# Part of the modulation moved from TensorE to VectorE, and one convolution tap of 33 FFN blocks computed by ScalarE and added by an accumulating transfer

**Profiler page.** The page is one execution under the profiler, slowest core; times in us unless marked ns, Lnnn a source line. Parts: engine busy times, 40 slices in busy tenths (PEclk is TensorE's granted clock), DMA queues, the critical chain, the costliest instruction groups (busy, mean ns, idle before and its releaser), DMA issues.

```text
span 1411.7 us, 17689 instructions; the slowest of 8 cores (1405.8 to 1411.7 us)
## 1 busy us (share of the span) xinstructions
PE 1227.4 (87%) x5826; PEld 558.5 (40%) x5826; DVE 1061.5 (75%) x825; ACT 625.3 (44%) x820; POOL 194.2 (14%) x336
## 2 busy tenths in 40 slices
PE   4769999979898996899978877898779999985898
PEld 0444333434343442344534433355334444432343
DVE  0259999327888888735545999999999999999422
ACT  1462323369899998314554563323233323332010
POOL 1012222000000000201113441111010111100000
PEclk9889999999999998899998998999999999998999
DMA  9926754412333242893434437685343343431122
GB/s 237 329 73 148 173 164 93 121 29 56 89 84 86 80 117 77 171 218 114 140 135 77 125 80 130 116 145 99 45 76 75 75 105 75 93 72 23 45 90 90
DMA packets 58905, 154.22 MB, mean 109 GB/s; under 512 B 6576, under 2 KB 8000, under 8 KB 56768
## 3 DMA queue, kind: packets, MB, share of 16 engines
q0 software_dynamic: 27680, 49.82, 24.0%
q1 hardware_dynamic: 31136, 103.27, 21.6%
HBM read 169.30 MB, written 33.56 MB: 144 GB/s over the span
## 4 chain that ended last, share of the span: by engine, by line
PE 57%; issue 17%; ACT 10%; DVE 9%; DMA 5%; SPq 0%; POOL 0%; ACTq 0%; DVEq 0%; POOLq 0%
PE psum L392 13%; PE psum L700 12%; PE psum L677 6%; DVE arena L1254 6%; PE psum L692 6%; PE psum L428 4%; PE psum L544 3%; DMA arena<-t1S 3%; PE psum L659 2%; ACT arena L1006 2%; PE psum L564 2%; PE psum L575 2%; PE psum L649 2%; PE psum L555 2%; ACT arena L917 1%
## 5 line engine op out<-in xcount | busy, mean ns | idle before, releaser
L1254 DVE SCALAR_TENSOR_TENSOR arena<-arena 128x1024 f32<-128x1024 f32 x384 | 464.5, 1283 | 12.5 <-ACT arena L1026 12.0
L392 PE MATMUL psum<-arena 128*128 128x512 bf16 x1024 | 241.8, 388 | 8.0 <-ACT arena L938 5.9
L677 PE MATMUL psum<-arena 128*128 128x512 bf16 x768 | 190.8, 406 | 52.4 <-ACT arena L1017 52.4
L692 PE MATMUL psum<-arena 128*128 128x512 bf16 x768 | 177.7, 385 | 16.1 <-DVE arena L1266 16.0
L700 PE MATMUL psum<-arena 128*128 128x512 bf16 x768 | 168.5, 379 | 1.6 <-DVE arena L1266 1.6
L392 PEld LDWEIGHTS psum<-arena 128*128 128x128 bf16 x1024 | 100.1, 100 | 135.0 <-issue 29.2
L677 PEld LDWEIGHTS psum<-arena 128*128 128x128 bf16 x768 | 77.4, 103 | 157.9 <-issue 84.1
L1031 ACT ACTIVATE arena<-arena 128x1024 f32<-128x1024 f32 x48 | 50.8, 1058 | 178.5 <-DVE arena L1254 178.5
L1026 ACT ACTIVATE arena<-arena 128x1024 f32<-128x1024 f32 x48 | 59.5, 1240 | 136.8 <-DVE arena L1266 136.7
L692 PEld LDWEIGHTS psum<-arena 128*128 128x128 bf16 x768 | 72.7, 99 | 101.7 <-issue 23.2
L700 PEld LDWEIGHTS psum<-arena 128*128 128x128 bf16 x768 | 75.0, 98 | 92.5 <-issue 2.1
(11 more groups left out here) (121 smaller groups left out, 1572.9 us busy)
## 6 DMA issues: line engine op xcount, KB each, us to landing
arena<-wup POOLq DMA_DIRECT2D x96, 256.0 KB, 4.8
arena<-wmod SPq DMA_DIRECT2D x40, 512.0 KB, 10.1
arena<-xtok SPq DMA_DIRECT2D x32, 512.0 KB, 13.6
arena<-win POOLq DMA_DIRECT2D x40, 256.0 KB, 5.4
gelS<-arena SPq DMA_DIRECT2D x8, 1024.0 KB, 7.7
arena<-gelS SPq DMA_DIRECT2D x8, 1024.0 KB, 4.8
t1S<-arena SPq DMA_DIRECT2D x32, 256.0 KB, 2.0
arena<-t1S SPq DMA_DIRECT2D x32, 256.0 KB, 4.6
```

Source lines behind the costliest of these rows:

```text
L392: i = e.matmul(out, wt[:, k * 128:(k + 1) * 128], src[:, k, :], start=k == 0, stop=k == 7)
L677: m = e.matmul(rows(out, 128), wgb[u % 3][:, k * 128:(k + 1) * 128], hf4[:, t0 + 4 * p:t0 + 4 * p + 4, k, :], start=k == 0, stop=k == 7)
L692: m = e.matmul(rows(out, 128), wub[u % 3][:, k * 128:(k + 1) * 128], hf4[:, t0 + 4 * p:t0 + 4 * p + 4, k, :], start=k == 0, stop=k == 7)
L1254: e.scalar_tensor_tensor(out=acc3s[u % 3], in0=gp3s[u % 3][:, dy:dy + 16, dx:dx + 64], scalar=V("ffn_conv_w", t * 24 + j), in1=acc3s[u % 3 ...
```

**Old kernel.**

- time, median of three runs: 1413.85 us (1412.58 to 1414.42)
- profiled execution: 1413.19 us, span of its slowest core 1411.7 us
- TensorE, VectorE, ScalarE busy over the span: 87%, 75%, 44%
- 130 to 260 us (pooling stage): TensorE 130.00 us busy, VectorE 115.20 us
- 260 to 480 us (recurrence stage): TensorE 196.05 us, VectorE 151.36 us, ScalarE 180.06 us
- 940 to 1000 us (FFN, no down product): TensorE 51.66 us, VectorE 60.00 us, granted clock 0.94
- 1060 to 1120 us (FFN with down product): TensorE 60.00 us, VectorE 56.40 us, granted clock 1.00
- 1240 to 1300 us (FFN, down product of the first half done): TensorE 43.81 us, VectorE 59.27 us, granted clock 0.93
- taps on VectorE (L1254): 753.2 to 1317.5 us, 384 of them
- FFN on the chain of waits: TensorE alone from 1051.24 us, the first block with down product near it; last block's up half at 1316.35 us; then 83.05 us of down products
- tap zero on ScalarE (L1026), starts at: 990.52, 1001.22, 1011.92 us (10.70 us apart); 1240 ns each; GELU (L1031) 1058 ns each

**Task.**

```
sh1, sc1, ga1, sh2, sc2, ga2 = split(silu(c) @ w_mod + b_mod, 6)     # 6 x 1024 for each batch element
hx = rmsnorm(x, g_pre_mix) * (1 + sc1) + sh1                         # 2048 tokens x 1024; 256 context tokens likewise
z = h @ w_in  ->  u_pool, u_lru, u_gate, g_pool, g_lru               # 1024 channels each
y_pool = pooling mixer over a 32 x 64 grid, windows 2, 4, 8, 16
y_lru = (scan forwards + scan backwards) * gelu(u_gate)
m = sigmoid(g_pool) * (y_pool @ w_proj_pool) + sigmoid(g_lru) * (y_lru @ w_proj_lru)
x = x + ga1 * rmsnorm(m @ w_out, g_post_mix)

def conv_ffn(h):                                                     # h: 2048 x 1024, w_up: 1024 x 6144
    g, u = split(h @ w_up, 2)
    g = depthwise_conv_3x3(g as 32 x 64 grid, ffn_conv_w) + ffn_conv_b      # nine taps
    return (gelu(g) * u) @ w_down                                    # w_down: 3072 x 1024
x = x + ga2 * rmsnorm(conv_ffn(rmsnorm(x, g_pre_ffn) * (1 + sc2) + sh2), g_post_ffn)
```

**Patch.** Four things change. (1) Four of the six later quarters of the modulation, outputs 3072 to 5119, leave TensorE: their weights are stored transposed, and in the recurrence stage VectorE multiplies each 128 x 1024 tile by the broadcast conditioning row and sums along the row, up to three tiles for each channel block n. One projection (zg 6) moves from the pooling stage to behind the first convolution, and zu(1) into the first channel block. (2) In 33 of the 48 FFN blocks (the list DT) tap 8 leaves VectorE: ScalarE multiplies the shifted image by the tap's weight into one buffer, prod, and a transfer on GpSimd's queue adds that buffer to the block's sums before tap 1. From block 9 on the sums rotate over four buffers instead of three. (3) The down product of the first 1024 tokens is spread over u = 26 to 46; the residual of that half is stored to the output itself, VectorE makes scale and gain in one operation from PSUM, and an accumulating transfer adds that to the output. (4) The order of the work on ScalarE and VectorE within a block changes with it.

```diff
+        acc4 = acc + [xt[0]]
+        prod = xt[1]
+
+        def sums_of(u):
+            return acc4[u % 3 if u < 9 else (u - 9) % 4]
...
-        aslot = [a0, spare + a0[0:24 - NSP]]
+
+        PAIRS = [0, 2, 4, 6, 8, 11, 13, 15, 17]
+        a0_lo = arena[:, 36 * 256:56 * 256].bitcast(BF16).rearrange("p (k n) -> p k n", n=1024)
+        a0_hi = arena[:, 68 * 256:94 * 256].bitcast(BF16).rearrange("p (k n) -> p k n", n=1024)
+
+        def a_out(u):
+
+            if u < 24:
+                return rows(a0[u], 512)
+            if u < 24 + NSP:
+                return rows(spare[u - 24], 512)
+            k = PAIRS[u - 24 - NSP]
+            return a0_lo[:, k:k + 2, 0:512] if k < 10 else a0_hi[:, k - 11:k - 9, 0:512]
+
+        def a_in(i, k):
+
+            if i < 8:
+                return a0[k][:, 128 * i:128 * i + 128]
+            if k < NSP:
+                return spare[k][:, 128 * (i - 8):128 * (i - 8) + 128]
+            return a0[PAIRS[k - NSP] + (i - 8) // 4][:, 128 * (i % 4):128 * (i % 4) + 128]
...
+        NCH = (4, 5)
+        COND = [[24, 25, 26], [27, 28, 29], [30, 31, 32], [33, 34, 35], [36, 37], [38, 39], [], []]
 
         MIXAT = {0: 0, 1: 1, 3: 2, 4: 3, 6: 4, 7: 5, 9: 6, 10: 7, 11: 8, 13: 9}
         TRAT = {m + 3: i for m, i in MIXAT.items() if m < 13}
 
         def obuf(i):
             return 1 if i > 8 and i % 2 else 0
+
+
+        DT = [u for u in range(12, 48) if u >= 21 or u % 3]
+
+        DNAT = {26 + 22 * p // 16: (p // 2, p % 2) for p in range(16)}
+        DONE = {u + 1: i for u, (i, hh) in DNAT.items() if hh}
+
+        def last_tap(u):
+            return 7 if u in DT else 8
...
             project_pool("u", 3, R4)
             e.wait_ge(*d_poolw[0])
             pool_mix(3)
-            mods(6)
             project_pool("u", 4, R4)
-            mod_columns(6)
             project_pool("zg", 4, R4)
-            mods(7)
             project_pool("u", 5, R4)
-            mod_columns(7)
             pool_mix(2)
             project_pool("zg", 5, R4)
-            mods(8)
             project_pool("u", 6, R4)
-            mod_columns(8)
-            project_pool("zg", 6, R4)
-            mods(9)
+            project_pool("zg", 7, R4)
             project_pool("u", 7, R4)
-            mod_columns(9)
             pool_mix(1)
-            project_pool("zg", 7, R4)
...
             zu(0)
             conv(0)
-            zu(1)
+            project_pool("zg", 6, R4)
             for n in N8:
...
+                if n == 0:
+                    zu(1)
...
             def tap0(u):
                 j = u % 24
-                if u > 2:
+                if u > 12:
+                    e.wait_ge(*s_a[u - 4])
+                elif u == 12:
+                    e.wait_ge(*s_xn2[15])
+                    e.wait_ge(*d_x1[0].last)
+                elif u > 2:
                     e.wait_ge(*s_a[u - 3])
                 elif u == 0:
                     e.wait_ge(*s_m.last)
                 e.wait_ge(*s_gp[u, 1])
-                e.activation(out=acc3s[u % 3], in_=gp3s[u % 3][:, 0:16, 0:64], func=AF.Identity, bias=V("ffn_conv_b", j),
+                e.activation(out=rows(sums_of(u), 64), in_=gp3s[u % 3][:, 0:16, 0:64], func=AF.Identity, bias=V("ffn_conv_b", j),
                              scale=V("ffn_conv_w", j)).then_inc(*s_tap0.tick(u))
 
+            def product8(u):
+
+                if u == DT[0]:
+                    e.wait_ge(*s_xn2[13])
+                    e.wait_ge(*d_x1[1].last)
+                else:
+                    e.wait_ge(*d_tap[DT[DT.index(u) - 1]])
+                e.wait_ge(*s_gp[u, 1])
+                e.activation(out=rows(prod, 64), in_=gp3s[u % 3][:, 2:18, 2:66], func=AF.Identity,
+                             scale=V("ffn_conv_w", 192 + u % 24)).then_inc(*s_prod.tick(u))
+
             def gelu(u):
-                e.wait_ge(*s_tap[u, 8])
-                e.activation(out=acc[u % 3], in_=acc[u % 3], func=AF.Gelu_apprx_tanh).then_inc(*s_gelu.tick(u))
+                e.wait_ge(*s_tap[u, last_tap(u)])
+                e.activation(out=sums_of(u), in_=sums_of(u), func=AF.Gelu_apprx_tanh).then_inc(*s_gelu.tick(u))
 
             for j in N16:
                 sig2(j)
...
             tap0(0)
             gate(1)
             for u in range(49):
-                v = u - 28
                 if 1 <= u < 7:
                     square1(9 + u)
-                if 0 <= v < 16 and v % 2 == 0:
-                    square3(v // 2)
-                if u < 47:
+                if u in DONE:
+                    square3(DONE[u])
+                if u < 11:
                     tap0(u + 1)
                 if 1 <= u < 7:
                     square2(9 + u)
...
                 if u == 20:
                     e.wait_ge(pe_done, full["mod", 47])
                     e.activation(out=modx[:, 40:48], in_=ps[5][:, 0:16:2], func=AF.Identity).then_inc(*s_modA.tick("ga2"))
-                if u:
+                if u < 10:
+                    if u:
+                        gelu(u - 1)
+                    gate(u + 2)
+                else:
+                    if u < 46:
+                        gate(u + 2)
+                        if u + 2 in DT:
+                            product8(u + 2)
                     gelu(u - 1)
-                if u < 46:
-                    gate(u + 2)
+                    if u < 46:
+                        tap0(u + 2)
...
+            def modulate(n, j):
+
+                if j < len(COND[n]):
+                    i = COND[n][j]
+                    e.wait_ge(*d_wm2[i % 2][i])
+                    e.scalar_tensor_tensor(out=wm2[i % 2], in0=wm2[i % 2], scalar=1.0, in1=sx, op0=ALU.mult, op1=ALU.mult,
+                                           accum_out=modx[:, i:i + 1]).then_inc(*s_cond.tick(i))
+
             cast_in(0)
+            e.wait_ge(*s_silu[1])
             for n in N8:
                 sums(n, 0)
                 if n:
...
                 if n:
                     gated(n - 1)
                 pregate(n, 1)
+                modulate(n, 0)
                 sums(n, 2)
-                if n == 1:
-                    e.wait_ge(*s_modA[9])
+                if n == 6:
+                    e.wait_ge(*s_cond.last)
+                    e.wait_ge(*s_modA[5])
                     e.tensor_tensor(out=modx[:, 16:40], in0=modx[:, 16:40], in1=V("b_mod", 16, 24), op=ALU.add).then_inc(*s_der.tick("bx2"))
                     e.wait_ge(*s_der["bx2"])
                     e.tensor_scalar(out=GG1, in0=modx[:, 16:24], scalar1=0.5, scalar2=None, op0=ALU.mult).then_inc(*s_der.tick("GG1h"))
                     e.wait_ge(*s_der["GG1h"])
                     e.tensor_tensor(out=GG1, in0=GG1, in1=V("g_post_mix", 0, 8), op=ALU.mult).then_inc(*s_der.tick("GG1"))
                     e.scalar_tensor_tensor(out=A2, in0=modx[:, 32:40], scalar=1.0, in1=V("g_pre_ffn", 0, 8), op0=ALU.add, op1=ALU.mult).then_inc(*s_der.tick("A2"))
+                modulate(n, 1)
                 if n < 7:
                     cast_in(n + 1)
                 if n < 6:
                     diag(e, n + 2)
+                modulate(n, 2)
                 scaled_in(n, 0)
...
+            def gained(i):
+
+                e.wait_ge(*s_rs3[i, 1])
+                if i:
+                    e.wait_ge(*d_add[i - 1])
+                else:
+                    e.wait_ge(*d_gg[1])
+                e.wait_ge(pe_done, full["dn", i, 1])
+                e.scalar_tensor_tensor(out=yd[0], in0=psum[:, 3072:4096], scalar=rs[:, 32 + i:33 + i], in1=GGb,
+                                       op0=ALU.mult, op1=ALU.mult).then_inc(*s_o.tick((i, 0)))
...
             for u in range(50):
-                v = u - 28
                 for q in R4:
+                    if 1 <= u <= 48 and 5 + q <= last_tap(u - 1):
+                        tap(u - 1, 5 + q)
+                    if q == 3 and u > 1:
+                        product(u - 2)
                     if u < 48:
                         tap(u, 1 + q)
-                    if 1 <= u <= 48:
-                        tap(u - 1, 5 + q)
                     if q == 1:
-                        if u > 1:
-                            product(u - 2)
                         if 1 <= u < 7:
                             gain1(9 + u)
                             resid1(9 + u)
-                        if 0 <= v < 16 and v % 2 == 0:
-                            gain2(v // 2)
-                            resid2(v // 2)
+                        if u in DONE:
+                            gained(DONE[u])
...
+            def add_tap(u):
+                e.wait_ge(*s_tap0[u])
+                e.wait_ge(*s_prod[u])
+                e.dma_start(out=sums_of(u), in_=prod, accum_op=ALU.add).then_inc(*d_tap.tick(u))
+
+            def add_out(i):
+
+                e.wait_ge(*s_o[i, 0])
+                e.wait_ge(*d_x1[i % 3][i])
+                e.dma_start(out=out_d[128 * i:128 * i + 128, :], in_=yd[0], accum_op=ALU.add).then_inc(*d_add.tick(i))
...
             load_wg(3)
```

(118 more changed lines are left out.)

63 lines of the change are left out of this document (28 added, 35 removed).

**Predicted.** VectorE was taken to pace the first 26 FFN blocks and TensorE to bound those from 26 on. The terms -16 + 9 - 13 - 25 = -45 us, with 4 us allowed for stalls, gave 1373 us, between 1345 and 1405 us.

**Effect.** The edit cost 2.3% of the run time.

The changed kernel takes 1446.03 us in the median, where the kernel before took 1414.13 us in the same comparison: 1.023 times as long, 95% interval 1.0216 to 1.0244. The change makes the kernel 2.3% slower.

What follows compares the result with a forecast made beforehand.

Steps and rivals of the forecast that it cites:

- -16 us in the pooling stage: Pooling stage: four modulation quarters (32 us) leave TensorE, but VectorE, 115 of 130 us busy, can give only 16 us.
- +9 us in the recurrence stage: Recurrence stage: VectorE's 16 extra multiply-and-sum operations at 1.2 us, some in its waits, some waiting for weights: +9 us.
- -13 us in the first 26 blocks of the FFN: First 26 FFN blocks: VectorE sets the pace at 10.7 us; eleven lose a 1.2 us tap, 13 us.
- TensorE bounds blocks 26 to 47, so 25 us go: FFN from block 26: TensorE needs 240 us where 265 us pass, VectorE would need 219 us; 25 us go.
- the loop through its one source buffer: FFN: product, GELU, tap zero and accumulating transfer (landing 6 us) loop in about 10.5 us, under TensorE's 10.9 us average.
- The way to the slower side that I named: FFN: accumulation takes 9 us among weight loads, loop 13.5 us for 27 blocks, time 1450 us; chance of slower 0.10.

**Why the forecast was wrong.**

I forecast 1373 us, 41 us less than before: -16 us in the pooling stage, +9 us in the recurrence stage, -13 us in the first 26 blocks of the FFN, -25 us in the last 22, and 4 us of stalls. Measured were 1446.0 us, 32 us more.

**The main cause.** The change moves VectorE's product of block u - 2 (the GELU's result times the up half) from the second quarter of a block's taps to the fourth: behind two or three more taps of 1.2 us each, and behind the gains, which used to follow it. This made the kernel slower. With that product alone put back, the changed kernel took 1383.8 us instead of 1446.0 us; with that product alone moved in the old kernel, it took 1512.6 us instead of 1414.3 us. The product frees a sums buffer, for which ScalarE's tap zero waits, and a pair of banks of PSUM (the memory that TensorE writes to), for which TensorE's next up half waits.

**Blocks 1 to 6 had no term in the sum.** I priced the first 26 blocks at VectorE's 10.7 us with eleven taps off, and gave the diff's reordering no term at all. The first six blocks also carry the last tiles of the merge stage (tiles that VectorE gains and scales and TensorE transposes). There tap zero waits for the product, and behind tap zero in ScalarE's queue stand the square, then GpSimd's row scale, VectorE's scaling, the transposes and the next tile's square. With the product late, VectorE waits 2.39 us for the row scale and 3.98 us for the square in block 1, and about as long in the others up to block 4, and the six take 110.8 us instead of 82.6 us. With the product back they took 81.1 us.

**"TensorE bounds blocks 26 to 47, so 25 us go" failed, by 49 us.** I added up each engine's work, 240 us of TensorE against 219 us of VectorE, took the larger, and set it against 265 us before (from 1051 to 1316 us). Measured from product 25 to product 47 were 279.5 us, against 255.7 us before. Adding up work presumes that the engines can run apart. Here the up half of a block waits for a product, the down product comes behind the up half in TensorE's queue, and VectorE waits for that down product before its gain, with the next product behind the gain. With the product late this ring closes at every finished down product: VectorE stood 57.5 us in 8 waits before the gains, TensorE 38.5 us in 13 waits for products. TensorE's busy time of 240.0 us and these 38.5 us make nearly the whole stretch. With the product back it was busy 229.5 us and waited 19.3 us, and the stretch took 249.0 us.

Of the 30.5 us between these two kernels, 19 us are thus TensorE's waits. Most of the rest is the clock after them: the 352 matmuls of the up halves took 94.1 us with the product late and 83.8 us with it back, and the mean granted clock of the stretch was 0.94 and 0.97. That the busy time of the changed kernel equals my 240 us is chance, for I had reckoned with full clock.

With the product back the term still fell short: 6.7 us were won instead of 25 us. VectorE was busy 246.2 of 255.7 us in this stretch before and TensorE 231.5 us, so VectorE was the fuller one over the whole of it, not TensorE. And the gain in one operation needs GpSimd's row scale, which the old first step of the gain did not: VectorE still waited 26.2 us before the 8 gains, where the old first step had waited 7.0 us.

The Trainium skill, in Perfetto Trace Analysis, section Sequencer Loop, describes an engine's sequencer as reading the next instruction, queueing it, and the instruction then waiting for its semaphores. The trace agrees: a product whose up half and GELU had ended by 1183.8 us began at 1195.05 us, behind a gain that waited 7.92 us. What reading the queue order would have told me is which instruction stands behind which wait; the sums of work can't show it.

**The accumulating transfer was priced rightly.** I gave its landing 6 us and the loop through its one source buffer 10.5 us; the landing was 4.9 us in the changed kernel, and blocks without tap 8 ran at 9.7 us. It was not quite hidden: VectorE waited 6.2 us in 3 times and ScalarE 14.2 us in 8 times for it. The way to the slower side that I named, a transfer of 9 us among the weight loads and with it a loop of 13.5 us a block, gave 1450 us, close to the 1446 us measured, but its mechanism is refuted. With the transfers taken out of the changed kernel it took 1476.8 us, 31 us more; with the product in place they are worth 23 us (1383.8 against 1406.8 us). The agreement of that number is chance. The Trainium skill, in DMA: Bandwidth & Descriptors, section SWDGE vs HWDGE vs iDMA, says that an accumulating transfer can only be issued from GpSimd; all 33 stand on GpSimd's queue here, beside the weight loads.

**The stages before the FFN.** I forecast -16 us in the pooling stage and +9 us in the recurrence stage. Measured: the first gate came 29.0 us earlier and the recurrence took 7.3 us more. The second term was close. The first was too small by nearly half because I took only what VectorE's passes could give, and they gave that: first and last pass began 168.3 us apart before (103.4 and 271.7 us) and 156.1 us after (100.1 and 256.2 us), 12 us less, and the first began 3.3 us earlier. The rest, 13.5 us, lies between the last pass and the first gate: 16 us before, 2 us after. Before, the recurrence's first convolution was still to be made in that time; TensorE, relieved of 32 us of modulation, can have had it ready sooner, which fits the trace but was not tried by a run. At the first FFN matmul the changed kernel was 19.2 us ahead, and lost all of it and 31 us more afterwards.

**Blocks 7 to 25**: 13 us forecast, 9.2 us measured. The eleven taps did go at 1.2 us each, but the new order costs 0.2 us a block: 10.9 us instead of 10.7 us with the same work. Tap 4 and tap 5 of one block now stand side by side, and the second reads the sums that the first writes. With the product put back, the blocks without tap 8 have two such neighbours, and their pitch is 9.9 us instead of 9.7 us. The runs of seven taps bear it out: 8.47 us without such a pair, 8.65 us with one, 8.84 us with two. No run tried the pairs by themselves.

**With the product in place** the changed kernel took 1383.8 us, 11 us above the forecast and inside its range, but that is in part luck, for one error offset part of the other. By its slowest core it was 15.1 us ahead at the first FFN matmul, where I had forecast 7 us, and it won 16 us in the 48 blocks (from product 0 to product 47), where I had forecast 38 us.

**What to carry to other kernels.**

When a diff moves an instruction within an engine's queue, look for what its result frees (buffers, banks of PSUM), who waits for that, and what stands behind that waiter in its own queue; the move is a cost of its own even if no work is added. Before you take the larger of two engines' work as a stretch's time, follow one ring of buffers between them and add up its latency: if each engine waits for the other within one block, the block takes as long as the ring. Put the operation that frees a shared buffer as early as its inputs allow, and the one that waits for a long chain, like a gain behind a down product, behind it or a block later.

**What the hardware showed that I had not expected.**

- A transfer that adds 512 KB into on-chip memory lands in 4.9 us, about as fast as a plain 256 KB weight load did before (4.5 us). The price shows elsewhere: from 940 to 1000 us the DMA engines are busy 0.92 of the time at 158 GB/s, where before it was 0.56 at 97 GB/s, and the weight loads on the same queue land in 8.7 us. They are issued far enough ahead: no wait of a compute engine for one appears in the trace.
- A wait can cost TensorE more than its own length. After 3.79 us of waiting for a product, an up half of 16 matmuls took 5.30 us at a granted clock of 0.68, between the two levels of 1.2 and 2.4 GHz; another, after 0.71 us, took 3.61 us at 1.00. But with the product put back, one after 3.01 us also took 3.61 us at 1.00, so the length of the last wait alone does not tell.
- ScalarE, at 44 to 46% busy over the whole span, took 33 more products of 1.15 us each without becoming a limit.
